# Order of the weight loads at the start of a feed-forward stage, 8 cores

### What does this kernel compute?

```python
# per layer; merged comes from the token mixer
mix = merged @ w_o                                  # 1024 -> 1024
x1  = layer_norm(ALPHA * x + mix, ln1_g, ln1_b)
h   = x1 @ w_up                                     # 1024 -> 2 * 2816
y   = conv_b + hc[:, 0:t]*cw[0] + hc[:, 1:t+1]*cw[1] + hc[:, 2:t+2]*cw[2]   # hc: past rows, then h
val, gate = y[..., :2816], y[..., 2816:]
ff  = (gelu(gate) * val) @ w_down                   # 2816 -> 1024
x2  = layer_norm(ALPHA * x1 + ff, ln2_g, ln2_b)
```

### What does the change do?

At the start of an ffn stage GpSimd first waits until the last quarter of the second residual tile has landed, and then issues the first three up weights. The down weights are no longer issued there, all four parts together, but one part each behind the up weights of pairs 4, 7, 10 and 13 of the first half.

```diff
+    WD_AFTER = (4, 7, 10, 13)
...
-    def ffn_wdn_pool(l):
-        for i, (k0, k1) in enumerate(WD):
-            pool.dma_start(out=wdn[:, k0:k1, :], in_=w_dn[l, :, k0:k1, :]).then_inc(
-                wd_in[i].h, wd_in[i].tick((l, "dn"), 16))
+    def ffn_wdn_pool(l, i):
+        k0, k1 = WD[i]
+        pool.dma_start(out=wdn[:, k0:k1, :], in_=w_dn[l, :, k0:k1, :]).then_inc(
+            wd_in[i].h, wd_in[i].tick((l, "dn"), 16))
 
     def ffn_pool(l):
-        ffn_wup_pool(l, 3, NPAIR + 3)
+        for ui in range(3, NPAIR + 3):
+            ffn_wup_pool(l, ui, ui + 1)
+            if ui in WD_AFTER:
+                ffn_wdn_pool(l, WD_AFTER.index(ui))
         ln_pool_((l, 2, 0), FF_TILES[0])
...
             begin_stage(pool, before(l, "ffn"))
+            xt_in[1][3].wait_ge(pool, ((l, 1), 1, 3))
             ffn_wup_pool(l, 0, 3)
-            ffn_wdn_pool(l)
             ln_pool_((l, 1), WO_TILES)
             ffn_pool(l)
```

### Where does the old version spend its time?

The page is one execution under the profiler, slowest core; times in us unless marked ns, Lnnn a source line. Parts: engine busy times, 40 slices in busy tenths (PEclk is TensorE's granted clock), DMA queues, the critical chain, the costliest instruction groups (busy, mean ns, idle before and its releaser), DMA issues.

```text
span 3048.9 us, 35108 instructions; the slowest of 8 cores (3031.6 to 3048.9 us)
## 1 busy us (share of the span) xinstructions
PE 2143.5 (70%) x12136; PEld 1083.5 (36%) x12136; DVE 1665.8 (55%) x2469; ACT 1131.0 (37%) x1552; POOL 477.8 (16%) x564
## 2 busy tenths in 40 slices
PE   4456539995558877886854665399955686978876
PEld 1234314442223334443422443144422332544433
DVE  7067425442657735775453773354436677357735
ACT  1221133321456625564243111432214565155523
POOL 1446300001100000000106562000011000100001
PEclk8777569998779988998976776699977799989988
DMA  9712541137334313331175118221273433043202
GB/s 166 86 26 31 60 120 30 32 56 151 111 114 69 63 35 104 56 56 35 35 168 73 26 25 126 53 44 31 43 152 124 120 63 55 35 116 52 49 28 80
DMA packets 253614, 220.92 MB, mean 72 GB/s; under 512 B 130304, under 2 KB 206848, under 8 KB 249088
## 3 DMA queue, kind: packets, MB, share of 16 engines
q0 software_dynamic: 28432, 91.76, 18.4%
q1 hardware_dynamic: 225008, 126.91, 17.3%
HBM read 247.86 MB, written 61.33 MB: 101 GB/s over the span
## 4 chain that ended last, share of the span: by engine, by line
PE 42%; DVE 18%; DMA 10%; issue 10%; ACT 9%; SPq 9%; POOL 2%; another core or an unknown queue 0%; DVEq 0%; ACTq 0%; POOLq 0%
PE psa L1652 12%; PE psa L1174 11%; PE psa L1681 9%; PE psa L1183 4%; DVE arena L1777 4%; DVE arena L731 4%; DMA arena<-xT 3%; ACT arena L1541 3%; SPq L611 3%; DMA arena<-res 3%; ACT arena L1711 3%; DVE arena L745 2%; DVE arena L1787 2%; ACT arena L1721 2%; DVE arena L1485 2%
## 5 line engine op out<-in xcount | busy, mean ns | idle before, releaser
L1652 PE MATMUL psa<-arena 128*128 128x512 bf16 (+1 forms) x3520 | 673.6, 352 | 135.1 <-ACT arena L1711 132.6
L1777 DVE SCALAR_TENSOR_TENSOR arena<-arena 128x1184 f32<-128x1184 f32 (+1 forms) x352 | 465.7, 1365 | 210.4 <-ACT arena L1721 210.4
L1652 PEld LDWEIGHTS psa<-arena 128*128 128x128 bf16 x3520 | 316.2, 99 | 490.9 <-issue 175.2
L1174 PE MATMUL psa<-arena 128*128 128x512 bf16 (+1 forms) x1920 | 398.3, 351 | 90.7 <-DVE arena L1220 54.3
L1681 PE MATMUL psa<-arena 128*128 128x512 bf16 (+2 forms) x2112 | 347.8, 327 | 79.0 <-DVE arena L1787 79.0
L1721 ACT ACTIVATE arena<-arena 128x1184 f32<-128x1184 f32 (+1 forms) x176 | 229.8, 1308 | 297.9 <-DVE arena L1766 163.0
L1466 DVE SCALAR_TENSOR_TENSOR arena<-arena,psa 128x512 f32<-128x512 f32 (+2 forms) x176 | 95.7, 556 | 416.7 <-PE psa L1681 210.7
L1529 ACT ACTIVATE arena<-arena 128x512 bf16<-128x512 f32 (+2 forms) x176 | 91.8, 532 | 563.4 <-DVE arena L1466 558.4
L1195 ACT ACTIVATE arena<-psa,arena 128x512 f32<-128x512 f32 (+1 forms) x240 | 149.3, 624 | 339.3 <-PE psa L1174 328.7
L1174 PEld LDWEIGHTS psa<-arena 128*128 128x128 bf16 x1920 | 174.8, 99 | 278.3 <-issue 101.3
L1681 PEld LDWEIGHTS psa<-arena 128*128 128x128 bf16 x2112 | 186.3, 101 | 236.1 <-issue 91.1
(11 more groups left out here) (144 smaller groups left out, 2454.7 us busy)
## 6 DMA issues: line engine op xcount, KB each, us to landing
arena<-w_up POOLq DMA_DIRECT2D x88, 512.0 KB, 5.1
res<-arena SPq DMA_DIRECT2D x44, 512.0 KB, 3.0
arena<-res SPq DMA_DIRECT2D x40, 512.0 KB, 5.9
arena<-w_m POOLq DMA_DIRECT2D x16, 1088.0 KB, 9.3
arena<-ufd SPq DMA_DIRECT2D x8, 1088.0 KB, 13.4
ufd<-arena SPq DMA_DIRECT2D x16, 512.0 KB, 6.3
ys<-arena SPq DMA_DIRECT2D x32, 256.0 KB, 2.2
arena<-ys SPq DMA_DIRECT2D x128, 64.0 KB, 2.2
```

What stands on the lines that cost most here:

```text
L1174: i_ = pe.matmul(pgt, w[:, 3 * k + i, :], xb[:, k, c0:c0 + n], start=k == 0, stop=k == KC - 1)
L1652: i_ = pe.matmul(out, wup[ui % 3][:, k, j, :], xb[:, k, c0:c0 + n], start=k == 0, stop=k == KC - 1)
L1777: step(dve.scalar_tensor_tensor(o, h[:, j, t:W + t], s_[:, c_:c_ + 1], o, ALU.mult, ALU.add), 1 if t == 2 else None)
```

### How long did it take before?

| what | value |
|---|---|
| time, median of 3 runs | 3054.22 us (3049.76 to 3127.16) |
| the profiled execution's own time | 3050.0 us |
| its span on the slowest core | 3048.9 us (others from 3031.6 us) |
| busy: TensorE, VectorE, ScalarE, GpSimd | 70%, 55%, 37%, 16% |
| chain that ended last, by engine | PE 42%, DVE 18%, DMA 10%, issue 10%, ACT 9%, SP queue 9% |
| of it DMA of residuals | from `xT` 3%, from `res` 3% |
| GpSimd idle before an up-weight issue (L1625) | 712.8 us in 88 issues, ended by TensorE |

### What did the forecast say?

Prediction: residual loads, sharing with weights, bound each ffn stage's start; 16 us landing plus 10.4 and about 7 us brings the third add some 25 us earlier, 2 x 25 = 50 us, so 3004 us, between 2988 and 3026.

### What happened to the run time?

The kernel now needs 1.6% less time.

| | before | with the change |
|---|---|---|
| time, median of 6 runs each | 3051.99 us | 3007.76 us |
| ratio to before, 95% interval | | 0.9837 (0.9813 to 0.9862) |
| the profiled execution's own time | 3050.0 us | 3002.13 us |
| its span on the slowest core | 3048.9 us (core 7) | 3001.1 us (core 4) |

The medians hold two runs each in which one die ran at a lower clock; the ratio leaves those out. The ratio is worth 1.63% of 3052 us, 49.7 us, with 42 to 57 us by its interval.

The account below looks back on a forecast made before the run.

Parts of the forecast that it names:

- The residual alone lands in 16 us, at 718.: Start of ffn stage: eight residual quarters without weights land after about 4.5 + 7 x 1.6 = 16 us, at 718.
- From there GpSimd issues three up weights and makes its first sum, TensorE needs five groups of matmuls and its own sums, 17.4 us in all, so the third add to the second tile starts near 736.: After the residual wait: 10.4 us of matmul groups, about 7 us of issues and sums; third add some 25 us earlier.
- Behind it is a chain from tile to tile that does not change.: After the third add: the change leaves the tile chain untouched, so the gain reaches the end in both layers, 50 us.
- The down weights find room under the up projection.: Up projection: a buffer asked for two pairs, some 17 us, ahead should cover one down-weight quarter in the queue.
- The strongest way to a slower kernel: Up projection: each of eight quarters holds up one pair by 8.6 us; 69 us lost, time 3073 us.

### Why was the prediction right?

Forecast were 3004 us, a gain of 50 us; measured were 3007.76 us as a median, and a ratio of 0.9837, 49.7 us. The mechanism came out, and each term of the sum within about 1 us. That the sum is nearer than its terms is luck: the residual landed 0.9 us later than forecast, and the work of GpSimd and TensorE behind it was about as much shorter.

The main cause: at the start of an ffn stage, in the first layer norm, the residual shared the DMA engines with weights that are needed later. Before, all weights of the ffn stage (7.34 MB as bf16, read as float32) were asked for beside the first two residual tiles (4.19 MB), and over 60 us the DMA engines gave the residual 21.8% of their time and the weights 70.5%. The first norm could not get on until VectorE's third add to the second tile, behind which it makes the variance of the first; that add came 58.4 us after the first residual request, and 33.1 us with the change (57.8 and 33.0 us as means of eight cores). The first norms of the two layers shrank from 191.2 to 166.8 us and from 190.5 to 164.9 us, 50.0 us in sum; no other stage moved by more than 2 us. Both ways of parting weights and residual show that the overlap was the cost: with the down weights moved under the up projection and no wait the kernel ran at 0.977 of before, and with the wait alone, the up and down weights following it at once, at 0.985.

- *The residual alone lands in 16 us, at 718.* That was summed from 4.5 us for the first quarter and 1.6 us for each of the seven others, the pace of a single tile's load before. GpSimd, released by the last quarter, issued its first up weight at 718.81, 16.6 us after the first request. The pace was right only as an average: on the slowest core the residual moved at 239 to 251 GB/s at first and at 390 to 410 GB/s later.
- *From there GpSimd issues three up weights and makes its first sum, TensorE needs five groups of matmuls and its own sums, 17.4 us in all, so the third add to the second tile starts near 736.* The add started at 735.26, 16.5 us after the wait ended. Right for the reason given: the wait on GpSimd stands ahead of the sums that TensorE needs, and TensorE, at a granted clock of 0.55 after standing, needs 3.23 us for the first group.
- *Behind it is a chain from tile to tile that does not change.* From the third add to the request for the third tile it was 28.3 us in both kernels, and the rest of the norm took 134 us (135 before). So the gain ahead of this chain was kept.
- *The down weights find room under the up projection.* There the DMA share rose from 0.37 to 0.53, and 215 us held the same work of VectorE and ScalarE as before. Below are the DMA issues of 95 us in which the four parts land (KB each, median us to landing). An up weight took 7.2 us there instead of 5.1, and each is asked for two pairs of up-projection blocks ahead, 14 to 17 us by the issues of that stretch. (GpSimd's 712.8 us of idle time before, which the forecast shared out over 88 issues as 8.1 us each, stand before 82 of them, 8.7 us each.) The strongest way to a slower kernel, that each quarter of the down weights stops one pair, would have cost 69 us; nothing of it is seen, the rest of the ffn stages differs by -0.4 and +0.7 us.

```profile
arena<-w_up POOLq DMA_DIRECT2D x12, 512.0 KB, 7.2
arena<-w_dn POOLq DMA_DIRECT2D x2, 1536.0 KB, 16.4
arena<-w_dn POOLq DMA_DIRECT2D x2, 1280.0 KB, 14.0
```

What the forecast counted in without naming it as a loss: the wait's place, ahead of GpSimd's sums, costs 9 to 11 us a layer. With the up weights asked for later, behind GpSimd's second sum of tile 2, and no wait, the first norms took 156.0 and 155.8 us and the kernel ran at 0.9755 of before.

### What carries over to other kernels?

A load that the next step waits for should not share its stretch with prefetches that are needed much later; what the overlap costs can be summed from the pace of the same load in a stretch where it is alone, and the gain is kept if what follows is an unbroken chain. A wait that delays a prefetch also holds everything behind it on that engine, so it belongs behind the work that others wait for, or the prefetch is put at a place in the program that comes late enough by itself. Check that the new place has room by the busy share there and by how long before its use a buffer is asked for.

### What did the runs show of the hardware that was not expected?

In these stretches the DMA time of the casting weight loads fits the float32 bytes that they read, and not the bf16 bytes that they write. With the change, 1.57 MB of bf16 took 14.2% of 62 us, 8.8 us of all 16 engines: 178 GB/s as written, 357 GB/s as read. The residual's and the stores' 5.78 MB, with no cast, took 26.8%, 16.6 us, 348 GB/s. Before, 7.34 MB of bf16 took 70.5% of 60 us, 42.3 us: 347 GB/s as read. A low GB/s beside full DMA engines is here the mark of casting loads.

Of two neighbouring cores (0 and 1, 2 and 3, 4 and 5, 6 and 7), the one that asked later for its residual also waited longer for it. With the down weights moved under the up projection and no wait, the odd cores had the slower first norms of layer 0 (161.4 to 164.2 us against 155.9 to 159.6 us), and they had asked at 693.8 to 695.3 us, the even ones at 687.3 to 690.0 us (each counted from its own core's start). It is not the odd number: with the change core 4 asked at 702.2 and core 5 at 697.1 us, and their third adds came 33.1 and 31.7 us after that. In the traces of the four kernels that wait for the residual (before, with the change, with the down weights moved and no wait, with the wait alone), over two layers and four pairs, the later core had the later third add in 31 of 32 cases. With the change core 4's residual moved at some 240 GB/s until about 709 us and at some 400 GB/s from there, and about then core 5's, at some 400 GB/s from its start, had landed. Two neighbours that share something on the way would look like this; no run takes them apart, so the cause stays open.
